# A two-layer transformer with an RWKV, latent-attention and expert block: half of w_o's columns as products of halves for three of four tiles, and the final expert sums begun in PSUM

## The edit

In each layer, for tiles 1 to 3 and the first half of w_o's columns (`h` = 0), the eight fp32 products become eight `mm3` of halves; tile 0 and `h` = 1 stay plain. The attention output of tiles 1 to 3 (`v_o_halves`, `a_o_high`) and the first w_o slot (`v_wo_halves`) are split for it; the subtraction of w_o writes over the slot's raw weights and so waits for the first bank of tile 0. The split of the first gate weights moves from ahead of the stage in between its steps. `WOL` and `WOH` are places for the new halves; the names of `both` give an fp32 view and an fp32r view. At the end TensorE first multiplies the residual by the identity into eight banks, then adds each tile's first expert row times a diagonal of its weights (`DW`); VectorE adds the second row, in two half rows, out of the bank. ScalarE's and GpSimd's scaling of tile 0 goes back to VectorE.

```diff
--- before.py
+++ after.py
@@ -408,17 +408,17 @@
         chunk = lambda a: lambda ap: ap[:, a:a + 1024]
         high = lambda j: WH[wh_of[j]]
 
-        def v_take(e, j, n):
+        def v_take(e, j, n, start=0):
 
             e.wait_ge(*d_ring[j % 3][j])
             if j in wh_before:
                 m, step = slot_done.get(wh_before[j], (d_ring[0], 0))
                 e.wait_ge(*m[step])
-            for a in range(0, n, 1024):
+            for a in range(start, n, 1024):
                 v_split(e, high(j), SL[j % 3], chunk(a), "w", j, a)
 
-        def a_take(e, j, n):
-            for a in range(0, n, 1024):
+        def a_take(e, j, n, start=0):
+            for a in range(start, n, 1024):
                 a_split(e, high(j), chunk(a), "w", j, a)
 
         halves = lambda j: (high(j)[1], SL[j % 3][1])
@@ -1051,7 +1051,7 @@
             e.tensor_tensor(tile_of(i)(lo[1]), tile_of(i)(HTf), tile_of(i)(hi[0]), ALU.subtract).then_inc(
                 *v_half.up(*tag, i))
 
-        def v_post_step(e, tag, i):
+        def v_post_step(e, tag, i, mean_beside=lambda: None, square_beside=lambda: None):
 
 
             z, c = POST[tag], slice(i, i + 1)
@@ -1060,6 +1060,7 @@
                 e.wait_ge(*vec.last)
                 e.scalar_tensor_tensor(MS[:, c], MS_H[:, c], eps6, MS_H[:, 4 + i:5 + i], ALU.add, ALU.add).then_inc(
                     *v_post.up(*tag, "mean", i))
+                mean_beside()
             if i and not (late and i == 3):
                 v_post_out(e, tag, i - 1, 0)
             if i < NT:
@@ -1071,6 +1072,7 @@
             if i:
                 v_post_out(e, tag, i - 1, 1)
             if i < NT:
+                square_beside()
                 e.wait_ge(*a_post[(*tag, "x", i)])
                 e.tensor_scalar(MS2[:, c], MS2[:, c], eps6, None, ALU.add).then_inc(*v_post.up(*tag, "mean2", i))
                 e.wait_ge(*g_pow[(*tag, "x", i)])
@@ -1114,40 +1116,103 @@
                 g_root(e, MS[:, i:i + 1], RS[:, i:i + 1], v_post[(*tag, "mean", i)], *tag, i)
                 g_root(e, MS2[:, i:i + 1], RS2[:, i:i + 1], v_post[(*tag, "mean2", i)], *tag, "x", i)
 
+        WOL = [None] + [both(f"WL{i}", U0 + c, 1024) for i, c in enumerate((7168, 13312, 14336))]
+        WOH = [[both(f"WO{l}{k}", U0 + 20480 - 5120 * l + 1024 * k, 1024) for k in range(4)] for l in range(2)]
+
         def p_wo(e, l):
+
+
             tag = ("wo", l)
             e.wait_ge(*v_att["o", (l, 3, 3)])
             for i in range(NT):
+                ts = slice(i * P, (i + 1) * P)
                 for h in range(2):
                     if i == 0:
                         loaded(e, WOJ(l, h))
-                    w = slot_w(512)(slot(WOJ(l, h)))
+                    elif h == 0:
+                        e.wait_ge(*a_half["O", l, i])
+                    w, lo = [slot_w(512)(x) for x in SL[WOJ(l, h) % 3]]
                     bk = bank(e, (*tag, h, i), v_post, (*tag, "half", h, i))
                     for k in range(8):
-                        t = mm(e, bk, HT[:, k, i * P:(i + 1) * P], w[:, k, :], k == 0, k == 7)
+                        if i and h == 0:
+                            if i == 1 and k % 2 == 0:
+                                e.wait_ge(*a_half["W", l, k // 2])
+                            hi = WOH[l][k // 2][1][:, k % 2 * 512:k % 2 * 512 + 512]
+                            t = mm3(e, bk, (k3(T16r)[:, k, ts], WOL[i][1][:, k * P:(k + 1) * P]), (hi, lo[:, k, :]), k == 0, k == 7)
+                        else:
+                            t = mm(e, bk, HT[:, k, ts], w[:, k, :], k == 0, k == 7)
                     t.then_inc(*p_post.up(*tag, "bank", h, i))
                 if i:
                     p_post_turn(e, tag, i - 1)
             for h in range(2):
                 slot_done[WOJ(l, h)] = (p_post, (*tag, "bank", h, 3))
 
+        def v_o_halves(e, l, i):
+            raw, hi = [tile_of(i)(ap) for ap in (HTf, T16f)]
+            e.tensor_scalar(hi.bitcast(I32), raw.bitcast(I32), -4096, None, ALU.bitwise_and).then_inc(
+                *v_half.up("O", l, i, "mask"))
+            e.wait_ge(*vec.last)
+            e.tensor_tensor(WOL[i][1].rearrange("p (k t) -> p k t", k=8), raw, hi, ALU.subtract).then_inc(*v_half.up("O", l, i))
+
+        def v_wo_halves(e, l):
+
+            j = WOJ(l, 0)
+            raw, lo = SL[j % 3]
+            e.wait_ge(*d_ring[j % 3][j])
+            for k in range(4):
+                e.tensor_scalar(WOH[l][k][0].bitcast(I32), chunk(1024 * k)(raw).bitcast(I32), -4096, None,
+                                ALU.bitwise_and).then_inc(*v_half.up("W", l, k, "mask"))
+            e.wait_ge(*vec.last)
+            e.wait_ge(*p_post["wo", l, "bank", 0, 0])
+            for k in range(4):
+                e.tensor_tensor(chunk(1024 * k)(lo), chunk(1024 * k)(raw), WOH[l][k][0], ALU.subtract).then_inc(
+                    *v_half.up("W", l, k))
+
         def v_wo(e, l):
+
             tag = ("wo", l)
-            v_take(e, GUJ(l, 0), 4096)
+            nothing = lambda: None
+            gate = lambda k: lambda: v_take(e, GUJ(l, 0), 1024 * k + 1024, 1024 * k)
+            beside = [(lambda: v_o_halves(e, l, 3), gate(0)), (nothing, gate(2)), (nothing, nothing), (nothing, nothing)]
+            e.wait_ge(*vec.last)
+            v_o_halves(e, l, 1)
+            v_wo_halves(e, l)
+            v_o_halves(e, l, 2)
             e.wait_ge(*d_row["mix", l])
             for i in range(NT):
                 for h in range(2):
                     v_post_half(e, tag, h, i)
-                v_post_step(e, tag, i)
+                v_post_step(e, tag, i, *beside[i])
+                if i < 2:
+                    gate(1 + 2 * i)()
             v_post_end(e, tag)
 
+        def a_o_high(e, l, i):
+            e.wait_ge(*v_half["O", l, i])
+            e.activation(tile_of(i)(T16r), tile_of(i)(T16f), ACT.Copy).then_inc(*a_half.up("O", l, i))
+
         def a_wo(e, l):
+
             tag = ("wo", l)
-            a_take(e, GUJ(l, 0), 4096)
-            for i in range(NT):
+            gate = lambda k: a_take(e, GUJ(l, 0), 1024 * k + 1024, 1024 * k)
+            a_o_high(e, l, 1)
+            a_post_half(e, tag, 0, 0)
+            for k in range(4):
+                e.wait_ge(*v_half["W", l, k])
+                e.activation(WOH[l][k][1], WOH[l][k][0], ACT.Copy).then_inc(*a_half.up("W", l, k))
+            a_post_half(e, tag, 1, 0)
+            a_o_high(e, l, 2)
+            a_post_step(e, tag, 0)
+            a_o_high(e, l, 3)
+            gate(0)
+            gate(1)
+            for i in range(1, NT):
                 for h in range(2):
                     a_post_half(e, tag, h, i)
                 a_post_step(e, tag, i)
+                if i == 1:
+                    gate(2)
+                    gate(3)
             a_post_step(e, tag, NT)
 
 
@@ -2782,7 +2847,7 @@
                 m.at["last",] = m.n
 
 
-        v_fin, a_fin, g_fin = mark("final_step", vec), mark("final_squared", act), mark("final_first", pool)
+        p_fin, v_fin, a_fin = mark("final_bank", pe), mark("final_step", vec), mark("final_squared", act)
         d_back = [mark(f"back{x}_in", queue, 16) for x in range(8)]
         d_out = [mark(f"out{i}", queue, 16) for i in range(NT)]
         YG = [place(f"YG{q}", 8192 + 1024 * q, 1024) for q in range(8)]
@@ -2796,6 +2861,21 @@
                     e.indirect_dma_start(YG[2 * i + q], None, y_scr, bass.IndirectOffsetOnAxis(
                         ap=slotu[:, 4 * q + i:4 * q + i + 1].bitcast(U32), axis=0)).then_inc(*d_back[2 * i + q].up("in"))
 
+        DW = [place(f"DW{i}", 16384 + P * i, P) for i in range(NT)]
+
+        def p_final(e):
+
+            for i in range(NT):
+                for h in range(2):
+                    bk = bank(e, ("fin", h, i), v_fin, ("y2", h, i))
+                    mm(e, bk, ident, X[:, i, 512 * h:512 * h + 512], True, False)
+            for i in range(NT):
+                e.wait_ge(*v_fin["diag", i])
+                e.wait_ge(*d_back[2 * i]["in"])
+                for h in range(2):
+                    mm(e, held("fin", h, i), DW[i], YG[2 * i][:, 512 * h:512 * h + 512], False, True).then_inc(
+                        *p_fin.up("y1", h, i))
+
         def v_final(e):
 
             def mean(i):
@@ -2808,17 +2888,23 @@
                 e.scalar_tensor_tensor(X[:, i], X[:, i], rs_f[:, i:i + 1], ROW, ALU.mult, ALU.mult).then_inc(
                     *v_fin.up("out", i))
 
+            e.wait_ge(*p_mo["up", NB - 1])
+            for i in range(NT):
+                e.tensor_scalar(DW[i], ident, w1[:, i:i + 1], None, ALU.mult).then_inc(*v_fin.up("diag", i))
             e.wait_ge(*d_row["final"])
             for i in range(NT):
-                c = slice(i, i + 1)
-                e.wait_ge(*d_back[2 * i]["in"])
-                e.scalar_tensor_tensor(X[:, i], YG[2 * i], w1[:, c], X[:, i], ALU.mult, ALU.add).then_inc(*v_fin.up("y1", i))
                 if i:
-                    mean(i - 1)
+                    if i >= 2:
```

(28 more changed lines are left out.)

## What the kernel has to compute

```python
def first_block(x, ...):
    for i in range(DEPTH):                      # 2 layers
        ...                                     # attention: tok (768 wide), mo (256 wide)
        o = jnp.concatenate([tok, mo], axis=-1) @ w_o[i]       # 512x1024 @ 1024x1024
        x = x + rms_norm(o, g_mix_post[i])
        h = rms_norm(x, g_ffn_pre[i])
        gu = h @ w_gate_up[i]                                  # 1024 x 5632
        f = (jax.nn.silu(gu[..., :D_FF]) * gu[..., D_FF:]) @ w_down[i]
        x = x + rms_norm(f, g_ffn_post[i])
    return x

def second_block(x, ...):
    ...                                         # RWKV-7, latent attention, gates, router
    x = x + hier_moe(h2, ...)                   # each token: w1 * y_first + w2 * y_second
    return rmsnorm(x, final_norm_g)
```

## The kernel as it stood

| | before |
|---|---|
| time, median of 3 runs | 2172.14 us (2171.66 to 2177.26) |
| time of the profiled execution | 2172.33 us |
| its span | 2170.5 us |
| its mean granted TensorE clock | 0.981 |
| TensorE busy (matmul) | 1997.6 us, 92% |
| VectorE busy | 1085.8 us, 50% |
| ScalarE busy | 644.4 us, 30% |
| GpSimd busy | 105.1 us, 5% |
| DMA | 266.88 MB, mean 123 GB/s |

### One profiled run, no edit

One profiled execution on the slowest core, in us unless ns is written; L12 is line 12 of the kernel. 1 busy time (PEld: TensorE's weight loads), 2 busy tenths in 40 slices (PEclk: granted clock), 3 DMA queues, 4 the chain that ended last, 5 costly groups with the idle time before them and its releaser, 6 DMA issues. The chain is left out here.

```text
span 2170.5 us, 29766 instructions
## 1 busy us (share of the span) xinstructions
PE 1997.6 (92%) x12430; PEld 1448.4 (67%) x12430; DVE 1085.8 (50%) x1975; ACT 644.4 (30%) x1206; POOL 105.1 (5%) x121
## 2 busy tenths in 40 slices
PE   8989999999999899999999999777898999989783
PEld 4766588888865566688888877666656788843331
DVE  5376545445445665554445465656346645532113
ACT  3265223223221464222223233333126422101001
POOL 0000000000000000000000000111000000011103
PEclk9999999999999999999999999999999999999897
DMA  8200245332230300232222241000020135699995
GB/s 288 78 1 1 78 155 215 133 116 79 80 134 5 122 1 1 78 108 87 90 105 78 88 155 39 24 3 3 24 78 21 59 98 192 255 359 422 424 422 222
DMA packets 114823, 266.88 MB, mean 123 GB/s; under 512 B 9047, under 2 KB 71870, under 8 KB 105918
## 3 DMA queue, kind: packets, MB, share of 16 engines
q1 hardware_dynamic: 108350, 250.24, 31.3%
q0 software_dynamic: 5760, 12.59, 1.6%
q10 hardware_dynamic: 576, 2.10, 0.2%
HBM read 258.62 MB, written 27.26 MB: 132 GB/s over the span
## 5 line engine op out<-in xcount | busy, mean ns | idle before, releaser
L236 PE MATMUL ps<-arena 64*64 64x64 f32 (+10 forms) x6374 | 783.7, 339 | 93.5 <-DMA arena<-in_moe_w_gu 17.6
L236 PEld LDWEIGHTS ps<-arena 64*64 64x64 f32 (+2 forms) x6374 | 437.5, 149 | 403.4 <-issue 286.8
L395 DVE TENSOR_SCALAR arena<-arena 128x1024 int32<-128x1024 int32 (+1 forms) x225 | 150.4, 669 | 122.0 <-PE ps L242 83.6
L246 PE MATMUL ps<-arena 128*128 128x128 f32 (+3 forms) x1182 | 161.3, 281 | 39.1 <-DVE arena L916 17.4
L246 PEld LDWEIGHTS ps<-arena 128*128 128x128 f32 (+3 forms) x1182 | 134.1, 150 | 86.9 <-issue 42.1
L240 PE MATMUL ps<-HTr,WH1r 128*128 128x512 f32 (+1 forms) x448 | 169.2, 378 | 2.4 <-ACT WH1r L402 1.2
L240 PE MATMUL ps<-HTr,WH0r 128*128 128x512 f32 (+1 forms) x448 | 169.3, 378 | 1.2 <-ACT T16r L1106 1.2
L402 ACT ACTIVATE WH0r<-arena 128x1024 fp32r<-128x1024 f32 x86 | 91.5, 1064 | 195.6 <-DVE slot2r L398 83.5
L242 PE MATMUL ps<-T16r,WH1r 128*128 128x512 f32 (+1 forms) x384 | 144.0, 375 | 0.0
L242 PE MATMUL ps<-T16r,WH0r 128*128 128x512 f32 (+1 forms) x384 | 143.9, 375 | 0.0
L402 ACT ACTIVATE WH1r<-arena 128x1024 fp32r<-128x1024 f32 x82 | 87.2, 1064 | 186.1 <-DVE slot0r L398 98.0
(11 more groups left out here) (525 smaller groups left out, 2955.5 us busy)
## 6 DMA issues: line engine op xcount, KB each, us to landing
arena<-in_moe_w_gu SPq DMA_DIRECT2D x30, 2048.0 KB, 26.1
arena<-in_w_gate_up SPq DMA_DIRECT2D x44, 1024.0 KB, 7.3
arena<-in_moe_w_down SPq DMA_DIRECT2D x32, 1024.0 KB, 29.7
arena<-in_w_down SPq DMA_DIRECT2D x8, 2048.0 KB, 7.7
arena<-in_w_in SPq DMA_DIRECT2D x7, 2048.0 KB, 8.2
arena<-in_w_in SPq DMA_DIRECT2D x9, 1024.0 KB, 5.4
arena<-in_w_o SPq DMA_DIRECT2D x4, 2048.0 KB, 7.8
arena<-in_w_down SPq DMA_DIRECT2D x4, 1536.0 KB, 6.8
```

What stands on the lines that cost most here:

```text
L236: return e.matmul(o, l, r, start=start, stop=stop, skip_group_check=True)
L246: return e.transpose(o, i, ident[0:n, 0:n])
L395: e.tensor_scalar(h.bitcast(I32), raw.bitcast(I32), -4096, None, ALU.bitwise_and).then_inc(*v_half.up(*name, "mask"))
```

## Forecast, written ahead of the run

The prediction took TensorE to bound both layers' w_o stages and what follows them. Its sum, −8.3 us there and −0.3 us in the tail, gave about 2163.6 us, range 2160.5 to 2168.0.

## On the chip

Change in run time: -0.33%.

| | before | after |
|---|---|---|
| time, median | 2174.7 us (2170.8 to 2179.2) | 2167.4 us (2164.4 to 2170.4) |
| ratio after to before | | 0.9967, 95% interval 0.9959 to 0.9975 |
| profiled execution: time, span | 2172.33, 2170.5 us | 2169.53, 2167.7 us |
| mean granted TensorE clock | 0.981 | 0.981 |

What follows compares the result with a forecast made beforehand.

Steps and rivals of the forecast that it cites:

- w_o time passes whole to the end: Behind the w_o stages: what follows is bound by TensorE too, so the 8.3 us removed should shift whole.
- the w_o term: Both layers' w_o stages: a bank costs 5.55 us instead of 6.93, removing 1.38 us six times, 8.3 us.
- the splits fit beside TensorE: w_o stage, tile 0: splits done by about 12 us, last ScalarE copy a microsecond later, before tile 1 at 13.9 us.
- The split of the first gate weights, moved in between the steps: Between w_o tiles: this split fits into periods of about 13 us, so no wait of TensorE.
- The bad case of the prediction: w_o stages: seven added VectorE splits per layer, 13.4 us, stand in TensorE's way twice; time about 2190 us.
- the failed step: Final sums: at clock 0.50 the last tile's two products cost about 3.5 us; sums end near 2163.5 against 2163.0.
- may bring the gathers forward by a microsecond: Tail: lighter VectorE and GpSimd work may bring the gathers a microsecond earlier; the tail is counted as −0.3 us.

## Afterwards

### Why the prediction was right in direction and size, and where two of its terms were off

**The main cause.** The gain comes from the two w_o stages. Three of eight banks per layer, computed as products of halves (three fp32r matmuls instead of one fp32 matmul), shorten a tile from 14.61 to 13.35 us; with w_o changed alone and the final sums left as they were, the kernel was 7.6 us faster (ratio 0.9965, 0.9954 to 0.9976), and the whole change 7.2 us (0.9967, 0.9959 to 0.9975). The forecast was 2163.6 us in a range of 2160.5 to 2168.0 from 2172.1; the measured 2167.4 us lies in the range, near its upper edge, partly because the kernel before itself measured 2174.7 us in the comparison.

**That w_o time passes whole to the end: right.** The prediction said that what follows is bound by TensorE and shifts. With the same six banks computed twice by plain products, 41.6 us of added TensorE work at this place, the kernel took 39 us more (36 to 43; ratio 1.0180, 1.0165 to 1.0196) and its trace 41.4 us more, although the expert stage behind it is fed by DMA.

**The size of the w_o term: 8.3 us forecast, 7.8 us in the traces, 7.6 us (5.2 to 10.0) measured with w_o alone.** The prediction took 0.231 us for a matmul of halves and so 1.38 us a bank. The tiles show 1.27 us in the first layer and 1.32 in the second: the matmuls come 0.233 us apart, and the first one behind transposes takes 0.32 us. The term was 6% too large.

**That the splits fit beside TensorE: right.** The prediction let VectorE and ScalarE split w_o beside tile 0. The last ScalarE copy of w_o ended 12.96 us after the stage began, against 13 us forecast, and TensorE had no idle time in the stage. The split of the first gate weights, moved in between the steps, cost nothing either: the gate products followed the last transposes as before. The bad case of the prediction, 26.8 us of splits in TensorE's way, did not occur.

**The tail: the failed step.** The prediction read a granted clock of 0.50 in the last 20 us before and priced the last tile's two plain products at 3.5 us. That put the end of the last sum 4.2 us behind the arrival of the last tile's first row (2163.5 against 2159.3 us), half a microsecond later than before; only with somewhat earlier gathers did it count 0.3 us gained. That clock belonged to a TensorE without work. With the change the clock was 1.00 from 2153 to 2160 us, the pair took 1.95 us, and from the row to the end of the last sum it was 2.8 us. With the eight products of the residual by the identity taken out, which run ahead of the sums, TensorE idled 10.6 us and yet only the first tile's products were slow; the later pairs took 1.96 us again. The clock of an idle stretch isn't the price of work that is put into it; this is a misread row, not a missing one. The Trainium skill, "TensorE: Matmul & The Clock Gate", Part 1, says that the clock follows how busy the engine has lately been and has two levels, 1.2 and 2.4 GHz; the trace agrees, with 0.50 without work and 1.00 from 2153 to 2160 us.

**What the tail did gain: 2.0 us, in two halves.** The tail, from the last expert's copy to the end, is 32.3 to 32.4 us in the traces of the three kernels with the old sums (before, with w_o changed alone, with six plain banks computed twice) and 30.3 to 30.7 us in all five traces with the new ones.

The first half is the earlier row. Before, the gathers issued while VectorE added full rows out of SBUF took 1.25 to 1.75 us on GpSimd instead of 0.94, and the last one ended 18.0 us behind the last expert's copy. In every kernel with the new sums, where VectorE reads one operand from PSUM, all eight took 0.93 to 0.98 us, and with the change the last ended at 15.8 us. Of these 2.2 us only 1.0 reached the row that the last tile waits for: TensorE took it up 20.2 us behind the copy, VectorE before at 21.1. That is the microsecond that the prediction had named ("may bring the gathers forward by a microsecond"). By the Trainium skill, "SBUF — State Buffer", "Who interferes with whom", a VectorE instruction with two SBUF inputs contends with a GpSimd instruction that reads SBUF; these rows agree in the direction, while a gather beside a row sum of 1.28 us was lengthened by 0.3 to 0.8 us. Which of the changes to the final sums frees the gathers was not tried alone; that it is the operand in PSUM is the reading of the rows, not a separate run.

The second half is the step behind that row, 2.8 us instead of 3.7. Here a rival stands untested. In the kernel before, VectorE's last two full-row sums took 1.49 and 2.10 us instead of 1.28 while GpSimd scaled tile 0 for 3.47 us beside them, and the change takes this scaling away too. Two sums of 1.28 us with the small step of 0.14 us between them would be an estimated 2.7 us without any product on TensorE. No run took the scaling away alone, so what TensorE's share of the sum adds to this half stays open.

**Why 7.8 and 2.0 us don't show as 9.8.** With the final sums changed alone the kernel measured 0.9998 of the time before (0.9989 to 1.0007) at one time and 0.9990 (0.9981 to 0.9999) at another, the whole change 0.9967 and 0.9951 (0.9937 to 0.9966). The granted clock falls to half for a few microseconds in stretches where TensorE has gaps, around 725, 1345, 1380, 1550 and 1900 us, not the same ones in each execution. In the first trace after, 700 to 745 us ran at 0.85 instead of 0.92 and the lead over before shrank there by 2.2 us; a second trace of the same kernel had 0.92 there, and its span was 4.1 us less. Of these 4.1 us nearly half is not the clock but an idle gap of TensorE of 2.09 us, just before 1544 us, for which the profile names no wait and which the second trace does not have; its cause stays open. Within the executions of the kernel before, time and mean clock go together: 2172.0 us at 0.982 and 2177.5 us at 0.977. By the Trainium skill, "TensorE: Matmul & The Clock Gate", "Terms", time at half clock costs half of itself: about 6.8 us more at half clock between 700 and 745 us would be an estimated 3.4 us, where the traces show 2.2. So the tail's 2.0 us are shown in the traces and by one of two timings, at the edge of its interval; whether the final part makes the clock falls ahead of it more frequent stays open.

### What to carry to other kernels

Where a stage is bound by TensorE alone and VectorE and ScalarE are half idle beside it, products of halves pay even for one bank in eight: price them as the distance between neighbouring matmuls at the same shape, and check that the splits end before the first product needs them. A clock read over an idle stretch does not give the price of work that will be moved there. Change two places at once only if each is larger than the scatter of an execution: here the 2 us of the tail were smaller than the 4.1 us between two executions of one kernel.

### What the runs showed of the hardware that was not expected

- An indirect gather took GpSimd 0.94 us beside a VectorE that read one operand from PSUM or idled, and 1.22 to 1.78 us beside one that added two SBUF operands.
- VectorE's sum of a full row took 1.28 us, and 1.49 to 2.10 us beside GpSimd's products of 128x512.
- After 10.6 us without work TensorE's first two pairs of plain products took 5.48 us together, and the next pair 1.96 us.
- Two traces of one and the same kernel had spans 4.1 us apart (2167.7 and 2163.6), with the granted clock 0.85 and 0.92 from 700 to 745 us and, in the longer one, 2.09 us of TensorE idle with no wait that the profile names.
